# More of the top-k rounds beside the latent query products, and tile 3's rounds ahead of the bits

### What does this kernel compute?

```python
def attend_block(args):
    qb_lat, qb_idx, wb, start = args
    q_pos = start + jnp.arange(Q_BLOCK, dtype=jnp.int32)
    rel = jax.nn.relu(jnp.einsum('bqhd,bsd->bqhs', qb_idx, k_idx))       # 8 index heads
    score = jnp.einsum('bqh,bqhs->bqs', wb, rel).astype(jnp.float32)
    score = jnp.where(key_pos[None, None, :] <= q_pos[None, :, None], score, -jnp.inf)
    _, sel = lax.top_k(score, n_sel)                                     # n_sel = 256
    kv_sel = jax.vmap(lambda a, i: a[i])(c_kv, sel.reshape(B, -1))
    ...
    logits = (jnp.einsum('bqhc,bqkc->bqhk', qb_lat, kv_sel).astype(jnp.float32)
              + bias.astype(jnp.float32))
    p = jax.nn.softmax(logits, axis=-1).astype(kv_sel.dtype)
    return jnp.einsum('bqhk,bqkc->bqhc', p, kv_sel)
```

### Which lines change?

The allowance of each latent query product goes from 3.2 to 8.5 us. Tile 3's rounds move from the list that is interleaved with the bits of tiles 6 and 7 to the list ahead of them. Two conditions are added to the handing out: no piece of a tile whose scores' room isn't free yet (`room_free`), and no `cut_top` while scores are still to be made. The work itself is the same.

```diff
-ROUNDS_AHEAD, ROUNDS_BESIDE, ROUNDS_BEHIND = (2,), (3, 4), (5,)
+ROUNDS_AHEAD, ROUNDS_BESIDE, ROUNDS_BEHIND = (2, 3), (4,), (5,)
...
+        CUT = 8.0
         queue = [step for i in ROUNDS_AHEAD for step in rounds(i)]
         spare = [step for i in ROUNDS_BESIDE for step in rounds(i)]
         late = [makes for group in zip(*(bits(i) for i in HALVED)) for makes in group]
         for n, makes in enumerate(late):
             queue += makes + spare[len(spare) * n // len(late):len(spare) * (n + 1) // len(late)]
         for i in HALVED:
-            queue.append((i, 8.0, lambda i=i: self.add("cut_top", i)))
+            queue.append((i, CUT, lambda i=i: self.add("cut_top", i)))
         queue += [step for i in ROUNDS_BEHIND for step in rounds(i)]
-        progress = [0.0, 0.0]
+        progress, weighed = [0.0, 0.0], [-1]
+
+        def room_free(i):
+            return room_before(i) is None or last_step(room_before(i)) <= weighed[0]
...
             progress[1] += us
-            while queue and progress[0] < progress[1]:
+            while queue and progress[0] < progress[1] and room_free(queue[0][0]) and not (queue[0][1] == CUT and score_steps):
                 i, cost, make = queue.pop(0)
                 score_up_to(i)
                 progress[0] += cost
                 make()
...
         for hd in range(HEADS):
             self.product(banks, ("cq",), "lat_q", hd)
-            choose(3.2, 2)
+            choose(8.5, 2)
...
                 self.add("w_weigh", s, l_rooms[s])
+                weighed[0] = s
```

### Where does the old version spend its time?

How to read it: one execution, slowest core, us unless ns; L and a number is a source line. 1 busy time by engine, 2 the same in 40 slices (tenths; PEclk the granted TensorE clock), 3 DMA queues, 4 the chain that set the end, 5 groups by cost and what they waited for, 6 DMA issues and landing times.

```text
span 3045.3 us, 33756 instructions
## 1 busy us (share of the span) xinstructions
PE 2820.8 (93%) x13053; PEld 2272.3 (75%) x13053; DVE 1415.0 (46%) x2742; ACT 1111.5 (36%) x2075; POOL 991.9 (33%) x669
## 2 busy tenths in 40 slices
PE   5999999699999999999989997778899999999998
PEld 4788887578888788887777645446777888888886
DVE  5543445345445445454445268889433212212224
ACT  5111114243443444434434458854523212112122
POOL 2222323443434334344312352231323323223231
PEclk8999999899999999999999999789999999999998
DMA  5332332322222222122121210000111111111211
GB/s 203 102 92 69 91 90 63 114 71 63 64 58 70 58 57 68 51 72 61 46 84 29 80 54 21 1 1 1 64 55 35 43 54 47 47 53 38 60 40 65
DMA packets 302778, 185.22 MB, mean 61 GB/s; under 512 B 11743, under 2 KB 296987, under 8 KB 301339
## 3 DMA queue, kind: packets, MB, share of 16 engines
q1 hardware_dynamic: 301466, 178.88, 20.1%
q10 hardware_dynamic: 1152, 4.19, 0.4%
HBM read 169.77 MB, written 13.28 MB: 60 GB/s over the span
## 4 chain that ended last, share of the span: by engine, by line
PE 80%; DVE 9%; issue 3%; ACT 3%; POOL 3%; DMA 1%; SPq 1%; DVEq 0%; ACTq 0%; POOLq 0%
PE psum L1290 68%; PE psum L1406 3%; PE psum L1355 2%; DVE top_t L1873 2%; DVE work_t L1875 2%; PE psum L1384 1%; PE psum L1528 1%; PE psum L1498 1%; PE psum L1423 1%; POOL w_lo_t L2357 1%; PE psum L1345 1%; POOL keep_t L2406 1%; PE psum L1508 1%; SPq L2456 1%; POOL work_t L2406 1%
## 5 line engine op out<-in xcount | busy, mean ns | idle before, releaser
L1290 PE MATMUL psum<-h_hi_t,w_hi_t 128*128 128x512 f32 x2576 | 1049.6, 407 | 62.1 <-POOL w_lo_t L2357 37.3
L1290 PE MATMUL psum<-h_hi_t,w_lo_t 128*128 128x512 f32 x2576 | 1017.0, 395 | 0.0
L1290 PE MATMUL psum<-h_lo_t,w_hi_t 128*128 128x512 f32 x2576 | 1017.0, 395 | 0.0
L2357 POOL TENSOR_TENSOR w_lo_t<-w_raw_t,w_hi_t 128x1024 fp32r<-128x1024 f32 (+4 forms) x223 | 487.2, 2185 | 1572.9 <-ACT w_hi_t L2032 1572.9
L1290 PEld LDWEIGHTS psum<-h_hi_t,w_hi_t 128*128 128x128 f32 x2576 | 492.4, 191 | 175.1 <-issue 51.7
L1290 PEld LDWEIGHTS psum<-h_hi_t,w_lo_t 128*128 128x128 f32 x2576 | 491.6, 191 | 107.3
L1290 PEld LDWEIGHTS psum<-h_lo_t,w_hi_t 128*128 128x128 f32 x2576 | 492.9, 191 | 97.8 <-issue 0.7
L2032 ACT ACTIVATE w_hi_t<-w_raw_t 128x1024 fp32r<-128x1024 f32 (+4 forms) x223 | 211.6, 949 | 390.3 <-PE psum L1290 198.0
L1672 DVE SCALAR_TENSOR_TENSOR x_t<-psum,mod_t,x_t 128x512 f32<-128x512 f32 x128 | 95.9, 750 | 301.0 <-PE psum L1290 300.9
L2148 ACT ACTIVATE prob_t<-prob_t,stat_t 128x256 f32<-128x256 f32 (+2 forms) x192 | 88.2, 460 | 239.2 <-DVE stat_t L1754 239.2
L1719 DVE TENSOR_TENSOR rot_t<-psum,cos_t 128x512 f32<-128x512 f32 x96 | 66.2, 689 | 210.8 <-PE psum L1290 193.2
(11 more groups left out here) (260 smaller groups left out, 3890.9 us busy)
## 6 DMA issues: line engine op xcount, KB each, us to landing
w_raw_t<-in_dil_w_in SPq DMA_DIRECT2D x64, 512.0 KB, 4.3
w_raw_t<-in_ada_w SPq DMA_DIRECT2D x48, 512.0 KB, 5.5
w_raw_t<-in_f_w_in SPq DMA_DIRECT2D x44, 512.0 KB, 3.8
w_raw_t<-in_conv_w_in SPq DMA_DIRECT2D x32, 512.0 KB, 4.3
w_raw_t<-in_w_mod SPq DMA_DIRECT2D x32, 512.0 KB, 5.6
w_first_t<-in_w_mod SPq DMA_DIRECT2D x8, 1024.0 KB, 13.5
x_park<-x_t SPq DMA_DIRECT2D x2, 4096.0 KB, 12.0
x_t<-x_park SPq DMA_DIRECT2D x16, 512.0 KB, 6.1
```

The source lines that it names most:

```text
L1290: done = e.matmul(bank_of(room), wp[:, s, k, :], ap[:, k, half_of(h)], start=(k == 0 and i == 0), stop=(k == kt - 1 and i == 2))
L2357: e.tensor_tensor(w_lo[:, s, 0:kt, :], w_raw[:, n % RAW, 0:kt, :], w_hi[:, s, 0:kt, :].bitcast(F32), ALU.subtract).then_inc(*up("w_lo", n))
```

### How fast was the old version?

| | before |
|---|---|
| median of 3 runs | 3044.14 us (3040.36 to 3048.62) |
| profiled execution, its own time / span | 3047.08 us / 3045.3 us |
| PE busy over the span | 2820.8 us (93%) |
| VectorE (DVE) busy | 1415.0 us (46%) |
| ScalarE (ACT) busy | 1111.5 us (36%) |
| GpSimd (POOL) busy | 991.9 us (33%) |
| mean granted TensorE clock | 0.957 |

### Faster or slower?

Slower: a run takes 1.5% more time than it did.

The changed kernel takes 3090.36 us (median of 4, 3086.39 to 3090.55) against 3042.25 us before; the ratio is 1.0152 with a 95% interval of 1.0133 to 1.017. That is 46 us (0.0152 x 3042), beyond the predicted range of 3024 to 3066.

A forecast was written before the change was run, and what follows sets the result against it. The prediction took VectorE as the scarce engine from the latent query products to the last attention step, with PE waiting for it. Its terms, 36 + 8 - 42 = +2 us, gave 3046 us, between 3024 and 3066.

The forecast's parts named there:

- the latent query products longer by 36 us: Latent query products: VectorE gets some 46 us more, idles only 12.5, and PE must wait with it: about 36 us longer.
- the 8 us for the key and value products: Key and value stage: more 0.357 us bit steps replace rounds, with more counts on busy ScalarE: 8 us added.
- the 42 us that attention was to give back: Attention: VectorE relieved of some 55 us, but PE, busy 80.8 of 108 and 70.9 of 85, can't follow fully: 42 off.
- VectorE's rounds hold TensorE: Latent query products: VectorE frees the scores' banks in program order, so PE must wait with it; stage about 36 us longer.
- 46 us more in the latent query products: Latent query products: 42 us more planned rounds, 5 of tile 2 and 28 of tile 3, give VectorE some 46 us more.
- relieved of 55 us of VectorE's work: Attention: some 55 us of VectorE's work leaves it, of which the stretch was to give back 42 us.
- The prediction's rival: Attention gives back nearly all 55 us as PE's stretches at clock 0.83 tighten: near 3028 us; faster by over 0.3%: chance 0.36.

### Why was the prediction wrong?

The prediction was 3046 us, a gain and a loss that cancel: the latent query products longer by 36 us, the key and value products by 8 us, attention shorter by 42 us. Measured were +42.9, +25.9 and -24.5 us, and the kernel went from 3042.25 to 3090.36 us. The sum was thus 42 us short, by 6.9, 17.9 and 17.5 us. Two steps failed. One is the 8 us for the key and value products, which left out that VectorE has to wait there for scores, and TensorE's clock. The other is the 42 us that attention was to give back, which took the relief of VectorE for that of the stretch whatever the order of the pieces.

The main cause of the loss is the allowance of 8.5 us of rounds with each latent query product. With it alone put back to 3.2 us the kernel took 3053.8 us against 3041.09 before, a ratio of 1.0039 instead of 1.0152: 34 of the 46 us go. With the old order of the rounds and 8.5 us kept, the ratio was 1.0129, so the order is worth 7 us there. The 12 us that stay with 3.2 us come with the order and the two conditions: attention takes 268.4 us instead of 251.2, with 46 of ScalarE's counts in it instead of 27, and the key products give back 10.8 us.

Point by point:

- That VectorE's rounds hold TensorE, because both take their instructions in the planner's order and VectorE frees the score banks, was right. The changed kernel shows 32.4 us of such waits from 1750 to 1985 us, 26.8 of them in the latent query products; before there were 2.1 us.
- VectorE was to get 46 us more in the latent query products, where it idled 12.5 us, and the stretch to grow by 36 us. The 46 was about right (44.0 us measured), but the idle time was hardly filled: 14.2 us before and 13.1 after. Most of it is waits for the scores (before for TensorE and for GpSimd's sums, after for TensorE alone). After the wait of 8.2 us, TensorE makes the next scores and VectorE waits 1.74 us for them in turn; three more such gaps of 1.8 us follow. More rounds lengthen the loop and leave such gaps. With an allowance of 4.8 us, which hands out about as much more as VectorE had idled, the stretch grew by 12.4 us.
- The key and value products were priced at +8 us and grew by 25.9. Between 3.2 and 8.5 us of allowance, with nothing else changed, they grow by 37.8 us. Two things were missed. First, VectorE's waits for scores. The first bit pieces and tile 4's first piece are reached early in the key products, so the scores they need are made one behind the other: VectorE waits 27.2 us for them and idles 38.7 us there instead of 17.6. Moving these scores ahead of the key products shortened that stretch by 42.2 us and lengthened the one before by 38.6, and the ratio stayed at 1.0149; moving them to another place gains nothing. Second, ScalarE: it is busy 53.10 of 53.10 us in the value products (40.93 of 45.40 before). With every count halved that stretch took 44.0 us and the kernel 3073.81 us instead of 3090.36.
- TensorE's clock wasn't in the sum at all. The same 163 matmuls of the key products are busy for 69.5 us at a granted clock of 0.69 in the changed kernel, for 59.1 us at 0.84 before, and for 51.1 us at 1.00 (164 recorded) with 3.2 us of allowance. In the stretch just ahead TensorE is busy 64.2 of 92.3 us and its clock is 0.71; before it was busy 45.7 of 49.4 us, at 1.00. So part of the loss is slower matmuls beside the waits: over the four stretches TensorE is busy 15.8 us longer than before for as many matmuls. One pair of score matmuls takes 1.12 us at a granted clock of 1.00 and 2.07 us at 0.50. The Trainium skill states in "Trainium Architecture — The Big Picture", section "What this means for kernel authors", that TensorE runs at 1.2 or 2.4 GHz depending on recent activity; on the two levels this pair agrees. That the waits for VectorE bring the clock down is inferred: with 3.2, 4.8 and 8.5 us of allowance they are 0.8, 7.8 and 26.8 us in the latent query products, and the clock there is 0.97, 0.87 and 0.71. How much of the loss is the clock's by itself stays open: no run changed the clock alone.
- Attention was to be relieved of 55 us of VectorE's work, a figure for which the prediction gives no working, and to give back 42. VectorE's busy time there fell by 43.6 us (209.62 to 166.03), and the stretch by 24.5. How far the stretch follows VectorE depends on the order of the pieces. Under the new order, 8.5 instead of 3.2 us took 40.9 us of VectorE's work out of attention and made it 41.7 us shorter. But the new order and the conditions had made it 17.2 us longer at 3.2 us, though VectorE was busy no more (206.90 us). With the old order kept, 8.5 us took 44.4 us of VectorE's work out and made it only 28.2 us shorter. What holds the rest in each case wasn't isolated. Behind its long wait TensorE is busy 19.1 to 19.75 us in 20, so there is little left to gain there. In the first 80 us of attention VectorE idles 37.7 us: the bits there go with ScalarE (busy 62.7 us), and behind them the queue stands still until tile 5's scores are made; then VectorE does both cuts and three of tile 5's rounds in one block of 28 us, for which TensorE waits 24.9 us.
- That block looks like the fault, but spreading it made things worse. With the same work spread over the following steps the longest wait fell to 8.4 us, these waits summed to 27.3 us instead of 25.4, TensorE's busy time from 2120 to 2140 us fell from 19.3 to 17.4 us, and the kernel took 3100.93 us.

The prediction's rival was that attention would give back nearly all of the 55 us and the kernel end near 3028 us. Even with all that the allowance did give back, 41.7 us, the stretches ahead of attention cost more: 80.8 us. The exchange gets worse the more is moved. From 3.2 to 4.8 us the stretches ahead took 14.2 us more, attention gave 16.2 back, and the time stayed (3053.8 and 3052.38 us). From 4.8 to 8.5 us the stretches ahead took 66.6 us more and attention gave 25.5 back.

### What carries over to other kernels?

Idle time of an engine in a stage is room for more work only if nobody waits for that engine between its idle gaps. Where the engine frees the buffers that feed it, expect a filler to lengthen the loop by its own length and to leave the gaps: here 12.8 us of it made the stretch 12.4 us longer. Before moving work into a stage, price that stage as if none of its idle time could be filled, and price the stages behind it too, because the queue then reaches other pieces there: here the key and value products cost 37.8 us where 8 were allowed. When one large wait stands out, ask whether the same work would be waited for in smaller pieces: here it was, and cost more.

### What did the runs show of the hardware?

In the latent query products of the changed kernel, where TensorE waits for VectorE 26.8 us in all and up to 8.2 us at a time, its granted clock is 0.71 on average, and the next stage, in which it is busy 69.51 of 81.00 us, still ran at 0.69. With an allowance of 3.2 us, 0.8 us of such waits went ahead and the key products ran at 1.00: the same matmuls were busy 18.4 us less, which is more than half of the 26.8 us of waits. The waits for VectorE aren't the only thing that goes with a low clock: in the kernel before, the key products ran at 0.84 behind a stretch at 1.00.
